# Queries and keys of seven head pairs by seven half products per block

## What was changed

For the pairs 1 to 7 the query and key strips of a group (a block) are made by seven products of 12 matmuls of 256 columns. VectorE makes four weight sums, three additions of products and one and a half more splits per block. Queries and keys have one buffer each; the token sums are made once, in pair 0; x is stored to DRAM and loaded back to make room. In the prologue the first modulation matmuls go between the transposes, and 27 filling matmuls replace 42.

```diff
+            def block(n, g, visit):
+                i = block_of(n, g)
+                r, q, z = block_banks(g)
+                early, late = slice(0, HALF), slice(HALF, T)
+                pe.wait_ge(block_l[DIRECT], i + 1)
+                if g == 0:
+                    pe.wait_ge(strip_taken, strips_before(n) + 2)
+                else:
+                    pe.wait_ge(block_added, 3 * i)
+                block_product(r, 0, 0, hh[:, 0:HK, early], hl[:, 0:HK, early], True, False)
+                visit(g, 1)
...
+                block_product(q, 1, 0, mh[:, 0], ml[:, 0], True, False)
+                pe.wait_ge(block_copied, 3 * i + 1)
+                block_product(r, 1, 1, mh[:, 1], ml[:, 1], False, False)
+                pe.wait_ge(block_copied, 3 * i + 2)
+                block_product(z, 0, 1, hh[:, HK:KT, early], hl[:, HK:KT, early], False, True)
+                visit(g, 4)
+                pe.wait_ge(block_l[SUM1], i + 1)
+                pe.wait_ge(block_copied, 3 * i + 3)
+                block_product(r, 2, 0, mh[:, 2], ml[:, 2], False, False)
+                visit(g, 5)
+                pe.wait_ge(block_added, 3 * i + 1)
+                block_product(q, 2, 1, hh[:, HK:KT, late], hl[:, HK:KT, late], False, True)
+                pe.wait_ge(block_l[LAST], i + 1)
+                pe.wait_ge(block_added, 3 * i + 2)
+                block_product(r, 3, 0, mh[:, 3], ml[:, 3], False, True)
...
+            def sum_pair(n, g):
...
+                nc.vector.tensor_tensor(pair_sum[:, 0], two[:, 0:HK], two[:, HK:KT], ALU.add).then_inc(pair_sums, 1)
+                nc.vector.tensor_tensor(pair_sum[:, 2], one[:, 0:HK], two[:, 0:HK], ALU.add).then_inc(pair_sums, 1)
+                dve.wait_ge(pair_sums, 4 * i + 1)
+                nc.vector.tensor_tensor(pair_sum[:, 1], pair_sum[:, 0], one[:, 0:HK], ALU.add).then_inc(pair_sums, 1)
+                dve.wait_ge(pair_sums, 4 * i + 3)
+                nc.vector.tensor_tensor(pair_sum[:, 3], one[:, HK:KT], pair_sum[:, 1], ALU.add).then_inc(pair_sums, 1)
+
+            def add_block(n, g, k):
...
+                kind, hf, bank = (("q", 0, z), ("k", 1, r), ("q", 1, q))[k - 1]
+                dve.wait_ge(block_prod, PRODUCTS * i + 3 + k)
+                dve.wait_ge(block_copied, 3 * i + k)
...
+            def pair(n):
...
+                mix_first(n, 4)
+                add_block(n, 0, 1)
+                sum_pair(n, 1)
+                split_block(split_l, n, 1, SUM0, block_l, wl)
+                add_block(n, 0, 2)
+                split_block(split_l, n, 1, DIRECT, block_l, wl)
+                mix_second(n)
+                add_block(n, 0, 3)
+                split_block(split_l, n, 1, SUM1, block_l, wl)
+                weigh(range(4))
+
+                split_block(split_l, n, 1, LAST, block_l, wl)
+                add_block(n, 1, 1)
+                take_group(n, 2)
+                take_ada(n)
+                take_probs(n, 0, True)
+                take_probs(n, 1, True)
+                sum_pair(n, 2)
+                add_block(n, 1, 2)
+                split_block(split_l, n, 2, DIRECT, block_l, wl)
+                add_block(n, 1, 3)
...
+                add_block(n, 2, 1)
+                if n < PAIRS - 1:
+                    split_v(split_l, n + 1, 0, l_ready, wl)
+                    split_v(split_l, n + 1, 1, l_ready, wl)
...
+                add_block(n, 2, 2)
+                mask_scores(n + 1, 0)
+                add_block(n, 2, 3)
...
             pe.wait_ge(diag1_done, NT)
             nc.tensor.matmul(spread1[:], ones[:], diag1[:], start=True, stop=True).then_inc(spread1_done, 1)
-            start_modulation(0)
+            modulation_tiles(0, (6, 7))
+            pe.wait_ge(start_taken, KT + 2)
+            hold(5)
             start_columns(0)
-            pe.wait_ge(start_taken, KT + 2)
-            hold(16)
-            start_highs((0, 1), range(RING))
+            hold(12)
+            for s in range(RING):
+                start_highs((0, 1), (s,))
             start_modulation(1)
             start_lows((0, 1), range(RING))
             start_columns(1)
-            hold(16)
+            hold(10)
...
-            hold(10)
```

More of the change, by code:

```diff
@@ L288, in y_bank, with first_bank @@
             return banks[(3, 7, 0, 1, 2, 6, 5, 4)[o]]
[L290 to L301, removed]
+        SUM0, DIRECT, SUM1, LAST = range(4)
+        def first_bank(s):
+            return banks[s] if s in (2, 3) else proj[s % 2]
@@ new lines, in v_slot_free, with block_slot_free @@
+        def v_slot_free(n, g):
+            if n == 1:
+                return strip_done, (4, 7, STRIPS + 1)[g]
+            return block_prod, PRODUCTS * (block_of(n, 0) - 1) + (3, 4, 7)[g]
+        def block_slot_free(n, g, kind):
+            before = strips_before(n)
+            if g == 0 and kind != SUM1:
+                return strip_done, {SUM0: 8 if n == 1 else before + 1, DIRECT: before + 2, LAST: before + 3}[kind]
+            if g == 0 and n == 1:
+                return strip_done, STRIPS
+            return block_prod, PRODUCTS * (block_of(n, g) - 1) + {SUM0: 3, DIRECT: 4, SUM1: 6, LAST: 7}[kind]
@@ new lines, in half_in_order @@
+        def half_in_order(group, which, src, dst, hf):
+            if group == 0 and which == "k":
+                return src, dst[:, HALF * hf:HALF * (hf + 1)]
+            if group == 0:
+                return (src.rearrange("p (b j r) -> p b j r", b=2, r=4),
+                        dst[:, HALF * hf:HALF * (hf + 1)].rearrange("p (b r j) -> p b j r", b=2, r=4))
+            j = slice(HALF // 4 * hf, HALF // 4 * (hf + 1))
+            return src.rearrange("p (j r) -> p j r", r=4), dst.rearrange("p (r j) -> p j r", r=4)[:, j]
@@ L532, in _ @@
             load_ada1(3)
[L534 to L563, removed]
+            def columns_of(kind, g, n):
+                return slice({"q": 0, "k": 1, "v": 2}[kind] * GROUPS * D + g * D + P * n,
+                             {"q": 0, "k": 1, "v": 2}[kind] * GROUPS * D + g * D + P * (n + 1))
@@ new lines, in load_raw, with load_ada @@
+            def load_raw(at, src):
+                sp.dma_start(raw_of(at[0]), src).then_inc(raw_in[at[0]], 16)
+            def load_ada(n, half):
+                sp.dma_start(ada_raw[:], ada[:, half * KT // 2:(half + 1) * KT // 2,
+                                             MOD1 * P + T * n:MOD1 * P + T * (n + 1)]).then_inc(ada_in, 16)
+            for s in range(FIRST, STRIPS):
+                kind, g = strip_of(s)
+                sp.wait_ge(h_ready, s - RING + 1)
+                sp.wait_ge(l_ready, s - RING + 1)
+                sp.dma_start(raw[:, s % RING], w_qkv[:, :, columns_of(kind, g, 0)]).then_inc(raw_in[s % RING], 16)
+                if s == 4:
+                    sp.wait_ge(hl_done, KT)
+                    load_ada(0, 0)
+                if s == 7:
+                    sp.wait_ge(acc_step, 4)
+                    load_ada(0, 1)
@@ new lines, in _ @@
+            sp.wait_ge(start_taken, KT)
+            sp.dma_start(x_held, xT[:]).then_inc(x_saved, 16)
+            sp.wait_ge(hl_done, KT)
+            load_v(1, 0)
+            sp.wait_ge(l_ready, 7)
+            load_block(1, 0, 0)
+            sp.wait_ge(l_ready, 8)
+            load_block(1, 0, 1)
+            sp.wait_ge(l_ready, STRIPS)
+            load_v(1, 1)
+            sp.wait_ge(acc_step, KT)
+            load_ada(1, 0)
+            for n in range(1, PAIRS):
+                before = strips_before(n)
+                sp.wait_ge(l_ready, before + 1)
+                load_v(n, 2)
+                sp.wait_ge(l_ready, before + 2)
+                load_block(n, 1, 0)
+                sp.wait_ge(l_ready, before + 3)
+                load_block(n, 1, 1)
+                sp.wait_ge(acc_step, KT * n + 4)
+                load_ada(n, 1)
+                wait_block_read(n, 0, 0)
+                load_block(n, 2, 0)
+                wait_block_read(n, 0, 1)
+                load_block(n, 2, 1)
+                if n < PAIRS - 1:
+                    sp.wait_ge(acc_step, KT * (n + 1))
+                    load_ada(n + 1, 0)
+                wait_block_read(n, 1, 0)
+                if n < PAIRS - 1:
+                    load_v(n + 1, 1)
+                else:
+                    load_out(1)
+                wait_block_read(n, 1, 1)
+                if n < PAIRS - 1:
+                    load_v(n + 1, 0)
+                    wait_block_read(n, 2, 0)
+                    load_block(n + 1, 0, 0)
+                    wait_block_read(n, 2, 1)
+                    load_block(n + 1, 0, 1)
+                else:
+                    load_out(0)
@@ new lines, in _ @@
+            wait_block_read(PAIRS - 1, 2, 0)
+            load_out(3)
+            wait_block_read(PAIRS - 1, 2, 1)
+            load_out(4)
+            sp.wait_ge(l_ready, QKV_STRIPS + 1)
+            load_out(2)
+            sp.wait_ge(l_ready, QKV_STRIPS + 2)
+            load_out(5)
+            sp.wait_ge(block_prod, PRODUCTS * BLOCKS)
```

(312 more changed lines are left out.)

488 lines of the change are left out of this document (243 added, 245 removed).

## The computation

```python
def dilated_mixture_attention(h, w_in, w_out):
    qkv = (h @ w_in).reshape(B, S, 3, DSW_GROUPS, DSW_HEADS, DSW_HEAD_DIM)
    for g, (window, dilation) in enumerate(DSW_PATTERNS):
        o, lse = dilated_window_attention(qkv[:, :, 0, g], qkv[:, :, 1, g], qkv[:, :, 2, g], window, dilation)
    weights = jax.nn.softmax(jnp.stack(lses, axis=0), axis=0)
    o = jnp.sum(weights[..., None] * jnp.stack(outs, axis=0), axis=0)
    return o.reshape(B, S, D_MODEL) @ w_out

cond = jax.nn.silu(c); mod = cond @ w_ada[i] + b_ada[i]
h = modulate(x, norm_mix[i], sh1, sc1)
x = x + g1[:, None, :] * dilated_mixture_attention(h, ...)
h = modulate(x, norm_ffn[i], sh2, sc2)
x = x + g2[:, None, :] * conv_ffn(h, ...)
return rms_norm(x, norm_final)
```

## The kernel as it stood

| | us |
|---|---|
| Time, median of 3 (lowest to highest) | 942.18 (941.74 to 942.84) |
| The profiled execution | 943.8 |
| its span | 942.0 |
| TensorE busy | 922.9 (98%) |
| VectorE busy | 579.1 (61%) |
| ScalarE busy | 445.5 (47%) |
| Score matmuls of line 806, first and last start | 83.7, 519.9 |
| TensorE busy, 235 to 285 us (head pairs) | 50.00 of 50 |
| VectorE busy, 235 to 285 us | 30.31 of 50 |
| TensorE busy, 640 to 700 us (up-projection) | 60.00 of 60 |
| VectorE busy, 640 to 700 us | 52.41 of 60 |

### Its profile

How to read it: one execution, slowest core, us unless ns; L and a number is a source line. 1 busy time by engine, 2 the same in 40 slices (tenths; PEclk the granted TensorE clock), 3 DMA queues, 4 the chain that set the end, 5 groups by cost and what they waited for, 6 DMA issues and landing times.

```text
span 942.0 us, 16200 instructions
## 1 busy us (share of the span) xinstructions
PE 922.9 (98%) x5828; PEld 797.4 (85%) x5828; DVE 579.1 (61%) x1261; ACT 445.5 (47%) x810; POOL 51.2 (5%) x75
## 2 busy tenths in 40 slices
PE   7999999999999999999999999999999999999995
PEld 6688888888888888888888888889999999888884
DVE  3444664745746557457565667888888888633325
ACT  7245435435344444453444555555666556432222
POOL 2000000000000000000000001411112111000000
PEclk9999999999999999999999999999999999999998
DMA  9865442343415332334242222367888876522302
GB/s 307 255 192 144 134 135 85 95 135 112 134 50 150 115 115 85 115 112 135 67 135 68 67 64 72 107 153 188 187 192 178 186 183 144 179 90 89 111 0 90
DMA packets 166528, 121.38 MB, mean 129 GB/s; under 512 B 4662, under 2 KB 149198, under 8 KB 166478
## 3 DMA queue, kind: packets, MB, share of 16 engines
q1 hardware_dynamic: 161088, 111.17, 39.1%
q0 software_dynamic: 5184, 9.44, 6.7%
q10 hardware_dynamic: 206, 0.08, 0.0%
HBM read 109.13 MB, written 2.10 MB: 118 GB/s over the span
## 4 chain that ended last, share of the span: by engine, by line
PE 90%; DVE 4%; DMA 2%; SPq 1%; ACT 1%; POOL 1%; issue 1%; DVEq 0%; POOLq 0%; ACTq 0%
PE bank L786 13%; PE bank L788 13%; PE bank L787 13%; PE bank L998 6%; PE bank L996 6%; PE bank L999 6%; PE bank L1045 4%; PE bank L1047 4%; PE bank L1046 4%; PE bank L870 3%; PE bank L846 3%; PE bank L813 2%; PE bank L879 2%; PE bank L806 1%; PE bank L881 1%; PE bank L880 1%
## 5 line engine op out<-in xcount | busy, mean ns | idle before, releaser
L1412 DVE TENSOR_TENSOR wl<-raw,wh 128x1024 fp32r<-128x1024 f32 (+1 forms) x127 | 150.5, 1185 | 176.9 <-ACT wh L1103 175.9
L786 PE MATMUL bank<-hh,wl 128*128 128x512 f32 x544 | 215.2, 396 | 0.0
L788 PE MATMUL bank<-hl,wh 128*128 128x512 f32 x544 | 212.0, 390 | 0.0
L787 PE MATMUL bank<-hh,wh 128*128 128x512 f32 x544 | 211.8, 389 | 0.0
L1103 ACT ACTIVATE wh<-raw 128x1024 fp32r<-128x1024 f32 (+1 forms) x127 | 130.4, 1027 | 60.3 <-PE bank L1047 50.9
L786 PEld LDWEIGHTS bank<-hh,wl 128*128 128x128 f32 x544 | 102.1, 188 | 23.9 <-issue 2.7
L788 PEld LDWEIGHTS bank<-hl,wh 128*128 128x128 f32 x544 | 102.1, 188 | 21.7
L787 PEld LDWEIGHTS bank<-hh,wh 128*128 128x128 f32 x544 | 102.2, 188 | 20.1
L996 PE MATMUL bank<-th,wl 128*128 128x256 f32 x304 | 84.8, 279 | 1.0 <-ACT p_copy L1280 0.9
L998 PE MATMUL bank<-th,wh 128*128 128x256 f32 x304 | 85.4, 281 | 0.0
L999 PE MATMUL bank<-tl,wh 128*128 128x256 f32 x304 | 85.1, 280 | 0.0
(11 more groups left out here) (221 smaller groups left out, 1600.2 us busy)
## 6 DMA issues: line engine op xcount, KB each, us to landing
raw<-in_attn_w_in SPq DMA_DIRECT2D x72, 512.0 KB, 3.8
ada_raw<-in_w_ada SPq DMA_DIRECT2D x16, 1024.0 KB, 5.4
raw<-in_ffn_w_up SPq DMA_DIRECT2D x25, 512.0 KB, 4.1
sums<-in_ffn_w_up SPq DMA_DIRECT2D x36, 256.0 KB, 3.3
raw<-in_ffn_w_down SPq DMA_DIRECT2D x17, 512.0 KB, 3.3
sums<-raw POOLq DMA_DIRECT2D x27, 256.0 KB, 4.9
ada<-in_w_ada SPq DMA_DIRECT2D x16, 256.0 KB, 6.8
raw<-in_attn_w_out SPq DMA_DIRECT2D x8, 512.0 KB, 3.6
```

Of the source, the lines that this page charges most:

```text
L786: nc.tensor.matmul(bank[:], wl[:, slot, t], xh[:, t], start=(t == 0), stop=False)
L787: nc.tensor.matmul(bank[:], wh[:, slot, t], xh[:, t], start=False, stop=False)
L788: last = nc.tensor.matmul(bank[:], wh[:, slot, t], xl[:, t], start=False, stop=(t == KT - 1))
L1412: nc.vector.tensor_tensor(dst, src, high.bitcast(F32), ALU.subtract).then_inc(done, 1)
```

## Forecast, written ahead of the run

TensorE was taken to bound the head pairs. Pairs losing 4 to 5 us against 2.7 won cost 9 to 16 us over seven; with the prologue's 3 us won, about +10 us on 942: 952 us, 928 to 968.

## On the chip

The edit cost 2.9% of the run time.

The kernel became slower: 970.87 us (970.23 to 971.0) against 942.51 us before, a ratio of 1.0291 with a 95% interval of 1.0279 to 1.0303, so about 28 us. Both times are medians of four executions. The forecast was 952 us, 928 to 968.

What follows compares the result with a forecast made beforehand.

Steps and rivals of the forecast that it cites:

- A block's products fall by 0.9 us, 2.7 us a pair: TensorE in the head pairs: a block falls from 10.8 to 9.9 us, about 19 us over 21 blocks.
- Second addition about 2 us late, third 1.3 us, other blocks 1 to 2 us: 4 to 5 us a pair: TensorE idle in the head pairs behind VectorE's in-order sums, splits and mix steps, 4 to 5 us a pair against 2.7 won.
- Nothing on the clock: Head pairs: the forecast's sum has no term for a change of TensorE's clock.
- The prologue wins 3 us: Prologue: may give 3 us more, for fewer fillers and modulation hidden behind transposes.
- The token sums in pair 0 cost 1 to 2 us at most: Pair 0: the token sums lie off the path, or cost 1 to 2 us.
- The way to a faster kernel (926 us): Head pairs: TensorE fills the gaps, idles under 1 us a pair, 926 us; faster by over 0.2% had chance 0.34.

## Review

### Why the prediction was wrong

The main cause of the measured outcome, 28.4 us slower, is VectorE's four weight sums per block: TensorE waits for additions and splits that VectorE does behind them. With the sums left out in all blocks but the first, the kernel took 939.3 us in place of 970.87; with those of each pair's second block alone left out, 7 of 21 groups, 950.11 us. The prediction named this chain and the direction, and missed the size: 952 us, at most 968. What failed is its sum: it priced what a pair loses at 4 to 5 us, where 5.8 were lost beside 2.85 won, put nothing for the clock, and counted on 3 us from the prologue that did not come.

- *A block's products fall by 0.9 us, 2.7 us a pair.* Right. In the trace after, four products run from 307.18 to 312.88 us, 1.42 us each, so seven take 10.0 us; two strips take 2 x 24 x 0.227 = 10.9 us. That is 0.95 us a block and 2.85 us a pair. That products are dearer than the strips they replace is ruled out.
- *Second addition about 2 us late, third 1.3 us, other blocks 1 to 2 us: 4 to 5 us a pair.* This is the largest term of the sum that was undersized. From one output sum to the next a pair takes 62.04 us before and, where the clock does not fall, 64.98 us after (424.31 to 489.29 us). Beside the 2.85 us won that is 5.8 us lost. The trace names 2.85 us at the second addition (forecast 2), 1.0 at the start of the next block, for the third (forecast 1.3), and 0.91 in the second block, 4.8 in all. That is still what was forecast; the last 1 us lies in the stops themselves, which were not counted. From the last matmul before the long wait to the first behind it the trace has 3.12 us (449.42 to 452.54), of which it names 2.85 as the wait, and the next matmul follows 0.19 us later in place of 0.12: about 0.24 us more at each of three waits a pair, and the rest at smaller breaks. The second addition came later than counted for three reasons that rows show: the first began 0.45 us after the end of its product, behind 2.8 us of small mix copies; additions in a rearranged order take 0.62 us, not 0.42; and VectorE waited 0.40 us for ScalarE's part of the split.
- *Nothing on the clock.* Left out. Behind the wait the granted clock fell in five of seven pairs, in one stretch to 0.52, which is mostly 1.2 GHz, and matmuls started 0.21 us apart, not 0.12. With 22 extra matmuls in each wait the clock stayed at 1.00 and the kernel took 966.72 us, 4.2 us less; up to the last pair's scores it was 5.2 us.
- *The prologue wins 3 us.* It won nothing. The same transposes of values start at 66.77 us before and at 67.14 us after. The first matmul of the strips moved from 21.08 to 23.46 us, and among the first strips TensorE waits for VectorE's split of the weights in both kernels (1.66 us before, 0.43 and 1.35 us after). This suggests that the filling matmuls that were taken out had stood in a wait; no run took the prologue's part back alone.
- *The token sums in pair 0 cost 1 to 2 us at most.* VectorE makes them from 68.4 to 77.8 us. TensorE lags by 0.37 us just before them and by the same 0.37 at the first scores behind them (84.06, not 83.69 us). So nothing shows against it; but their last two splits fall into the next pair, which took more than the others, and whether they have a part in that was not tried.
- The sum, up to the last pair's scores, 28.3 us: 0.4 for the prologue, 7 x 2.94 = 20.6 for the pairs at the full clock, 5.2 for the clock (4.2 in the time of the whole kernel), and 2.1 more in the first of these pairs (67.57 us with the extra matmuls, 62.52 before). Of these 2.1 the trace names 0.55 us for ScalarE's copy of the values and 1.11 us for its first addition. Forecast were -3 for the prologue and 9 to 16 for the pairs. Against the middle of that, 3.4 of the 19 us of the miss are the prologue, about 5 the clock, about 8 the pairs and 2 the first pair.
- *The way to a faster kernel (926 us), that VectorE has earned a lead in the value strips and TensorE hardly waits.* It has none where it counts: the first addition began 0.45 us after the end of its product in six of seven pairs and 1.9 us after it in the first, where an addition for which nothing stood ahead began after 0.04 us. It idles elsewhere, 40.6 us of waits for products between 150 and 500 us, where no sum can use them in this order.

That the wait follows the work was shown by order alone: with the same sums moved behind the third addition (and ScalarE's two splits exchanged to match) the kernel took 965.83 us, and TensorE waited 2.44 us per pair for the split of the sum instead of 2.85 us for the addition. The Trainium skill (PSUM — Partial Sum Buffer, Engine vs sequencer instructions) says that VectorE's queue is strictly first in, first out; by that rule a ready addition cannot pass the sums ahead of it, and the trace after agrees: the product for the second addition ended at 314.46 us, and the addition began at 318.18 us, behind the four sums and the split.

Even without the sums the change is worth only 3.8 us (ratio 0.9954) of the 19 us that the products give: 10.9 us are still waited for additions. How much of that is the extra splits and how much the additions was not tried.

### What to carry to other kernels

A product scheme that saves TensorE an eighth of its columns turns each saved piece into several short steps on other engines, and TensorE stops between its products for them. Before taking it, write down what stands in program order between two additions on the engine that makes them, and compare that time with the products that can run meanwhile; here 5.1 us stood against 2.8 us once per pair, and the wait of 2.85 us was as much as the pair had won. VectorE's busy share in the pairs, 80%, does not show it.

### What the runs showed of the hardware

- The wait of 2.85 us left TensorE's clock alone in two of seven pairs (granted clock 1.00 in the windows of the last two) and lowered it in five (0.95 to 0.97 over their windows of 66 us). Waits of 2.44 us, with the sums moved behind the third addition, lowered it in some pairs too (0.75 from 320 to 325 us) and left it alone in others (1.00 from 250 to 260 us). Waits of 0.6 to 1.3 us in the run without the second block's sums lowered it nowhere (1.00 over 470 us).
- The Trainium skill (TensorE: Matmul & The Clock Gate, What's actually happening) gives the two levels as 1.2 and 2.4 GHz. The starts of 256-column matmuls lie 0.213 us apart behind the wait and 0.119 elsewhere; an estimate from the two levels, 256 columns at one a cycle, gives 0.213 and 0.107, so the trace agrees at the lower one and is a little over at the higher one.
- VectorE's addition of 256 elements per partition to the keys took 0.41 us where the order is kept (first group) and 0.59 to 0.60 us where it is rearranged (the other groups); the additions to the queries, all rearranged, took 0.59 to 0.63 us.
